# Large expert lane of a mixture-of-experts layer: plain fp32 matmuls and a ring of twelve weight slices in place of rounded halves and eight places

**Profiler page.** The page is one execution under the profiler, slowest core; times in us unless marked ns, Lnnn a source line. Parts: engine busy times, 40 slices in busy tenths (PEclk is TensorE's granted clock), DMA queues, the critical chain, the costliest instruction groups (busy, mean ns, idle before and its releaser), DMA issues. The chain is left out here.

```text
span 1631.2 us, 26890 instructions
## 1 busy us (share of the span) xinstructions
PE 1459.3 (89%) x10225; PEld 961.5 (59%) x10225; DVE 992.1 (61%) x1314; ACT 668.4 (41%) x733; POOL 279.6 (17%) x242
## 2 busy tenths in 40 slices
PE   4999988788997479999999999999999999999991
PEld 4898853587754355665564664665655655646650
DVE  3589876845342775665664674665656656656744
ACT  4444344221213245454453463462553544534520
POOL 3003303403002021121120220211211201202200
PEclk9999997687998579999999999999999999999995
DMA  4222001000101569999999999999999999999976
GB/s 136 78 78 89 28 1 62 2 4 3 67 1 63 224 233 410 421 421 421 421 413 400 423 413 415 413 411 421 411 401 421 414 402 420 416 407 421 401 327 263
DMA packets 86195, 455.81 MB, mean 279 GB/s; under 512 B 13413, under 2 KB 27806, under 8 KB 36882
## 3 DMA queue, kind: packets, MB, share of 16 engines
q1 hardware_dynamic: 77808, 437.99, 66.4%
q0 software_dynamic: 7392, 16.79, 2.7%
q10 hardware_dynamic: 930, 0.10, 0.0%
HBM read 447.23 MB, written 16.78 MB: 284 GB/s over the span
## 5 line engine op out<-in xcount | busy, mean ns | idle before, releaser
L2258 DVE TENSOR_TENSOR weights_lo<-weights_raw,weights_hi 128x2048 fp32r<-128x2048 f32 x192 | 430.3, 2288 | 145.8 <-ACT weights_hi L2185 144.0
L2185 ACT ACTIVATE weights_hi<-weights_raw 128x2048 fp32r<-128x2048 f32 x192 | 357.9, 1906 | 45.4 <-DMA weights_raw<-in_exp_w_down 31.4
L2085 PE MATMUL bank<-weights_hi,gathered_parts 128*128 128x512 f32 x1024 | 256.8, 393 | 3.0 <-DVE gathered_parts L2265 3.0
L2105 PE MATMUL bank<-weights_raw,gathered_small 128*64 128x512 f32 x1024 | 230.3, 597 | 0.0
L2085 PEld LDWEIGHTS bank<-weights_hi,gathered_parts 128*128 128x128 f32 x1024 | 192.1, 189 | 52.3 <-issue 9.4
L2027 POOL TENSOR_TENSOR small<-small 128x1 f32<-128x1 f32 x48 | 54.8, 1141 | 824.6 <-DVE out_rows L2354 581.4
L2085 PE MATMUL bank<-weights_hi,activation_parts 128*128 128x512 f32 x512 | 137.2, 411 | 21.5 <-ACT weights_hi L2185 21.2
L2105 PEld LDWEIGHTS bank<-weights_raw,gathered_small 128*64 128x64 f32 x1024 | 69.2, 137 | 129.4 <-issue 125.6
L2085 PE MATMUL bank<-weights_lo,gathered_parts 128*128 128x512 f32 x512 | 137.6, 391 | 0.0
L2085 PEld LDWEIGHTS bank<-weights_hi,activation_parts 128*128 128x128 f32 x512 | 93.6, 192 | 54.8 <-ACT weights_hi L2185 30.6
L2105 PE MATMUL bank<-weights_raw,activation_small 128*64 128x512 f32 x512 | 120.4, 602 | 0.0
(11 more groups left out here) (455 smaller groups left out, 2089.9 us busy)
## 6 DMA issues: line engine op xcount, KB each, us to landing
weights_raw<-in_exp_w_gu SPq DMA_DIRECT2D x256, 1024.0 KB, 12.5
weights_raw<-in_exp_w_down SPq DMA_DIRECT2D x128, 1024.0 KB, 12.8
ring<-in_w_in SPq DMA_DIRECT2D x13, 1024.0 KB, 5.2
weights_raw<-y_rows SPq DMA_DIRECT2D x16, 512.0 KB, 9.9
w<-in_w_out SPq DMA_DIRECT2D x4, 1024.0 KB, 6.9
h<-in_x SPq DMA_DIRECT2D x4, 512.0 KB, 5.1
xn_rows<-xh SPq DMA_DIRECT2D x4, 512.0 KB, 2.6
out<-h SPq DMA_DIRECT2D x4, 512.0 KB, 5.8
```

The costliest lines, as they stand in the source:

```text
L2085: mm = MM(o[:, :], stationary, w[:, q, c0 + j * 512:c0 + (j + 1) * 512], start=first, stop=False)
L2105: mm = MM(o[SB * i:SB * (i + 1), :], stationary, w[:, 512 * i:512 * (i + 1)], start=first, stop=False)
L2185: C(w_hi[:, s % 4, :], raw8[:, j, :], ACT.Copy).then_inc(hi_ok, 1)
L2258: V.tensor_tensor(w_lo[:, s % 4, :], raw8[:, j, :], w_hi[:, s % 4, :].bitcast(F32), ALU.subtract).then_inc(lo_ok, 1)
```

**Starting point.**

| what | value |
| --- | --- |
| time, median of 3 runs | 1633.38 us (1631.7 to 1633.6) |
| the profiled execution's own time | 1632.91 us |
| span of the profile | 1631.2 us |
| granted TensorE clock, mean over the span | 0.939 of full speed |
| TensorE matmul busy | 1459.3 us (89%) |
| VectorE busy | 992.1 us (61%) |
| ScalarE busy | 668.4 us (41%) |
| splits on VectorE, L2258, x192 | 430.3 us, mean 2288 ns |
| splits on ScalarE, L2185, x192 | 357.9 us, mean 1906 ns |
| fp32 matmul records elsewhere in the kernel, L830, 128x512, x128 | 58.5 us, mean 601 ns |
| lane B's fp32 matmul records, L2105, x1536 | 597 and 602 ns mean |
| expert weights loaded, 384 slices | 1024 KB each, 12.5 to 12.8 us from issue to landing |
| transfer rate in the expert loop, by the slices of the span | 400 to 423 GB/s |

**Task.**

```python
def expert_block(args):                       # xblk: 128 rows of one expert
    xblk, e = args
    hgu = xblk @ w_gu[e] + b_gu[e]            # 128x1024 @ 1024x2048
    glu = jnp.minimum(hgu[:, :1024], 7.0)
    lin = jnp.clip(hgu[:, 1024:], -7.0, 7.0)
    act = (lin + 1.0) * glu * jax.nn.sigmoid(1.702 * glu)
    return act @ w_dn[e] + b_dn[e]            # 128x1024 @ 1024x1024
yb = lax.map(expert_block, (xb, blk_e)).reshape(n_rows, D)
y = jax.ops.segment_sum(yb * row_g[:, None], row_tok, num_segments=n_tok + 1)[:n_tok]
```

**Modification.** Lane A multiplies the loaded slices in plain fp32, as lane B does. The copies `weights_hi` and `weights_lo` are gone, with the split of the rows and activations and their semaphores. The room of one of them holds four more places for loaded slices, so that a ring of twelve takes all 24 slices of an iteration in turn. One semaphore, `used`, counts slices that TensorE has used and releases the place for the next load. The one-hot row `who` for the bias products is written after a wait for the small lane's output of the iteration before.

```diff
@@ memory
-    m.xg_a = at("gathered_parts", arena + 64 * K, 2 * KD * P, F32R)
-    m.act_a = at("activation_parts", arena + 72 * K, 2 * KD * P, F32R)
+    m.xg_a = at("gathered", arena + 64 * K, KD * P)
+    m.act_a = at("activation", arena + 72 * K, KD * P)
...
-    m.w_hi = at("weights_hi", arena + 96 * K, 4 * 2048, F32R)
-    m.w_lo = at("weights_lo", arena + 128 * K, 4 * 2048, F32R)
+    m.raw_more = at("weights_raw_more", arena + 96 * K, 4 * 2048)
@@ experts
+    NS, NC_RING = 24, 12
+    ring = [raw8[:, j, :] for j in range(8)] + [m.raw_more[:, 2048 * j:2048 * (j + 1)] for j in range(4)]
@@ sync: loads of one iteration
-                for j in range(8):
-                    sp.wait_ge(hi_ok, at + (j + 1))
-                    sp.wait_ge(lo_ok, at + (j + 1))
-                    sp.dma_start(raw8[:, j, :], gu(eB, j)).then_inc(m.raw_in[j], 16)
-                for j in range(4):
-                    sp.wait_ge(b_used, at + (j + 1))
-                    sp.dma_start(pair(j), dn(eA, j)).then_inc(m.raw_in[j], 16)
...
+                for c in range(KD, NS):
+                    sp.wait_ge(used, at + (c + 1))
+                    to = ring[c % NC_RING]
+                    if c < 2 * KD:
+                        load = sp.dma_start(to, gu(eB, c - KD))
...
+                    load.then_inc(m.raw_in[c % NC_RING], 16)
@@ tensor
-            def three(outs, stationary, k0, s, before):
-                n = 512 * len(outs)
-                tiles = [(k0 + u, u * n) for u in range(2048 // n)]
-                pe.wait_ge(hi_ok, before + (s + 1))
-                for k, c in tiles:
-                    passes(outs, stationary[0][:, k, :], w_hi, c, s % 4, first=(k == 0))
-                    passes(outs, stationary[1][:, k, :], w_hi, c, s % 4)
-                pe.wait_ge(lo_ok, before + (s + 1))
-                for k, c in tiles:
-                    mm = passes(outs, stationary[0][:, k, :], w_lo, c, s % 4)
-                mm.then_inc(a_used, 1)
+            def weights(c, b):
+                pe.wait_ge(m.raw_in[c % NC_RING], b * 32 + 16 * (c // NC_RING + 1))
+                return ring[c % NC_RING]
+
+            def hidden(k, b):
+                w = weights(k, b)
+                for j in range(4):
+                    mm = MM(bank[j][:, :], xgA[:, k, :], w[:, j * 512:(j + 1) * 512], start=(k == 0), stop=False)
+                mm.then_inc(used, 1)
+
+            def down(i, b):
+                w = weights(2 * KD + i, b)
+                for u in range(2):
+                    for j in range(2):
+                        mm = MM(bank[j][:, :], actA[:, 2 * i + u, :], w[:, 1024 * u + j * 512:1024 * u + (j + 1) * 512],
+                                start=(i == 0 and u == 0), stop=False)
+                mm.then_inc(used, 1)
...
-            pe.sem_inc(a_used, 4)
+            pe.sem_inc(used, NC_RING)
@@ scalar
-            def high_part(s, b, at):
-                j, k = (s, 16) if s < KD else (s - KD, 48)
-                act.wait_ge(m.raw_in[j], b * 48 + k)
-                act.wait_ge(a_used, at + (s + 1))
-                C(w_hi[:, s % 4, :], raw8[:, j, :], ACT.Copy).then_inc(hi_ok, 1)
@@ vector
-            def low_part(s, at):
-                j = s if s < KD else s - KD
-                dve.wait_ge(hi_ok, at + (s + 1))
-                V.tensor_tensor(w_lo[:, s % 4, :], raw8[:, j, :], w_hi[:, s % 4, :].bitcast(F32),
-                                ALU.subtract).then_inc(lo_ok, 1)
...
+                dve.wait_ge(yB_ok, b + 1)
                 for i, w in enumerate((P, SB)):
...
-                for s in range(4, KD):
-                    low_part(s, at)
```

More of the change, by code:

```diff
@@ L1743, in route @@
     first_ok = sem("first_expert_known")
-    m.raw_in = [sem(f"weights_loaded{k}") for k in range(8)]
+    m.raw_in = [sem(f"weights_loaded{k}") for k in range(12)]
     m.raw8 = m.raw[:, :].rearrange("p (k n) -> p k n", k=8)
@@ L1905, in experts @@
     bank, ident, h3, raw8 = m.bank, m.ident, m.h3, m.raw8
[L1906 to L1911, removed]
+    NS, NC_RING = 24, 12
+    ring = [raw8[:, j, :] for j in range(8)] + [m.raw_more[:, 2048 * j:2048 * (j + 1)] for j in range(4)]
+    xgA, actA = (x[:, :].rearrange("p (k s) -> p k s", k=KD) for x in (m.xg_a, m.act_a))
     yA, yB = m.y_a, m.y_b
@@ L1930, in experts @@
     sem = m.sem
-    hi_ok, lo_ok, a_used, b_used = (sem(n) for n in (
-        "weights_hi_ready", "weights_lo_ready", "split_weights_used", "plain_weights_used"))
+    used = sem("weights_used")
     ready, ids_ok, gates_ok, who_ok, idx_ok, scatA, scatB = (sem(n) for n in (
@@ L1935, in experts @@
     rowsA_in, rowsB_in, xA_up, xB_up = (sem(n) for n in ("rows_loaded", "small_rows_loaded", "rowsT_up", "small_rowsT_up"))
-    xA_hi, xA_lo, xB_ok = (sem(n) for n in ("rowsT_hi_ready", "rowsT_lo_ready", "small_rowsT_ready"))
-    hA_up, gluA, linA, sigA, midA, actA_ok, actA_up, actA_hi, actA_lo, yA_up, yA_ok = (sem(n) for n in (
+    xA_ok, xB_ok = (sem(n) for n in ("rowsT_ready", "small_rowsT_ready"))
+    hA_up, gluA, linA, sigA, midA, actA_ok, actA_up, actAT, yA_up, yA_ok = (sem(n) for n in (
         "hidden_up", "glu_ready", "linear_ready", "sigmoid_ready", "linear_times_glu_ready", "activation_ready",
-        "activationT_up", "activationT_hi_ready", "activationT_lo_ready", "out_rows_up", "out_rows_ready"))
+        "activationT_up", "activationT_ready", "out_rows_up", "out_rows_ready"))
     hB_up, gluB, linB, sigB, midB, actB_ok, actB_up, actBT, yB_up, yB_ok = (sem(n) for n in (
@@ L1958, in every_other, with pair @@
         return x[:, at:at + 2 * P - 1:2]
-    def pair(j):
-        return raw8[:, j, :].rearrange("p (k n) -> p k n", k=2)
+    def pair(x):
+        return x.rearrange("p (k n) -> p k n", k=2)
     with nc.Block() as block:
@@ L1972, in rest @@
                 eB = sp.value_load(m.eint[0:1, bass.ds(b + NIT, 1)], min_val=0, max_val=NE - 1)
-                for j in range(8):
-                    sp.wait_ge(hi_ok, at + (j + 1))
-                    sp.wait_ge(lo_ok, at + (j + 1))
-                    sp.dma_start(raw8[:, j, :], gu(eB, j)).then_inc(m.raw_in[j], 16)
-                for j in range(4):
-                    sp.wait_ge(b_used, at + (j + 1))
-                    sp.dma_start(pair(j), dn(eA, j)).then_inc(m.raw_in[j], 16)
-                for j in range(4, 8):
-                    sp.wait_ge(b_used, at + (j + 1))
-                    sp.dma_start(pair(j), dn(eB, j - 4)).then_inc(m.raw_in[j], 16)
+                for c in range(KD, NS):
[3 more added lines that the diff above has]
+                        load = sp.dma_start(to, gu(eB, c - KD))
+                    elif c < 2 * KD + 4:
+                        load = sp.dma_start(pair(to), dn(eA, c - 2 * KD))
+                    else:
+                        load = sp.dma_start(pair(to), dn(eB, c - 2 * KD - 4))
+                    load.then_inc(m.raw_in[c % NC_RING], 16)
             with sp.Fori(0, last) as b:
@@ L1986, in _ @@
                 eN = sp.value_load(m.eint[0:1, bass.ds(b + 1, 1)], min_val=0, max_val=NE - 1)
[L1987 to L1993, removed]
+                for c in range(KD):
+                    sp.wait_ge(used, b * NS + (NS + c + 1))
+                    sp.dma_start(ring[c], gu(eN, c)).then_inc(m.raw_in[c], 16)
             rest(last, last * NS)
@@ L2112, in small_hidden @@
                 q, c = small(k)
-                pe.wait_ge(m.raw_in[k], b * 48 + 32)
-                sides(bank[4], xgB[:, q, c], raw8[:, k, 0:1024], first=(k == 0))
-                sides(bank[5], xgB[:, q, c], raw8[:, k, 1024:2048], first=(k == 0)).then_inc(b_used, 1)
+                w = weights(KD + k, b)
+                sides(bank[4], xgB[:, q, c], w[:, 0:1024], first=(k == 0))
+                sides(bank[5], xgB[:, q, c], w[:, 1024:2048], first=(k == 0)).then_inc(used, 1)
             def small_out(j, b):
-                pe.wait_ge(m.raw_in[4 + j], b * 48 + 48)
+                w = weights(2 * KD + 4 + j, b)
                 for u in range(2):
                     q, c = small(2 * j + u)
-                    mm = sides(bank[7], actB[:, q, c], raw8[:, 4 + j, 1024 * u:1024 * (u + 1)], first=(j == 0 and u == 0))
-                mm.then_inc(b_used, 1)
+                    mm = sides(bank[7], actB[:, q, c], w[:, 1024 * u:1024 * (u + 1)], first=(j == 0 and u == 0))
+                mm.then_inc(used, 1)
             def add_bias(o, j):
@@ L2137, in _ @@
             with pe.Fori(0, last + 1) as b:
-                pe.wait_ge(xA_hi, b * 2 + 2)
-                pe.wait_ge(xA_lo, b * 2 + 2)
+                pe.wait_ge(xA_ok, b * 2 + 2)
                 pe.wait_ge(xB_ok, b + 1)
                 pe.wait_ge(yA_ok, b * 2 + 2)
-                for s in range(KD):
-                    three(bank[0:4], xgA, s, s, b * NS)
-                pe.wait_ge(who_ok, b + 1)
+                for k in range(KD):
+                    hidden(k, b)
+                pe.wait_ge(who_ok, b * 2 + 2)
                 for j in (0, 2, 1, 3):
@@ L2155, in _ @@
```

(47 more changed lines are left out.)

**Effect.** New time over old: 1.0507, so slower.

| | before | after |
| --- | --- | --- |
| time, median of 4 runs | 1632.54 us (1631.25 to 1633.6) | 1715.09 us (1712.76 to 1717.79) |
| ratio, 95% interval | | 1.0507 (1.0488 to 1.0525), slower |
| span of the profile | 1631.2 us | 1711.0 us |
| granted TensorE clock over the span | 0.939 | 0.953 |
| VectorE busy | 992.1 us | 523.1 us |

The change made the kernel 82.5 us slower, although it took 469 us of work from VectorE and 349 us from ScalarE. The same bytes are moved: 455.8 MB in both profiles.

A forecast was written before the change was run, and what follows sets the result against it. TensorE was taken to bind the expert loop at 69.0 us an iteration instead of 63.2. Sixteen iterations add 93 us and an earlier start saves 3: 1633 + 93 - 3 = 1723 us, range 1700 to 1742 us.

The forecast's parts named there:

- That two limits lay close together, and the transfers would drop out: Expert loop: DMA busy 0.99, TensorE 61.94 of 64 us; afterwards transfers, fitting 63.2 us, no longer fill a 69.0 us iteration.
- That the work taken from ScalarE and VectorE sat beside the critical work: Expert loop: the splits removed from ScalarE and VectorE were beside the critical work; lane A's TensorE time changes on the path.
- the bare passes: Lane A on TensorE before the change: fp32r passes without waits, 0.227 us each, 32.7 us an iteration.
- The size of the fp32 term: Lane A after: 48 fp32 matmuls, two records of 0.436 us each, 41.8 us against 37.2 us with waits before.
- The rest of the iteration: Expert loop: biases, lane B and transposes stay as they were, 64.4 - 37.2 = 27.2 us.
- The period: Expert loop: one iteration of lanes A and B takes 69.0 us after, bound by TensorE, against an average 63.2 us.
- The loop as a whole: Sixteen iterations of the expert loop cost 16 x (69.0 - 63.2) = 93 us more.
- The clock near 1.0: Expert loop: granted TensorE clock near 1.0 after, since TensorE has no more idle stretches there.
- The start 3 us earlier: Start of the expert loop: the first iteration begins some 3 us earlier, not waiting for the split rows.
- That twelve places hide the uneven use: Ring of loaded slices in the expert loop: twelve places hide the uneven use; no separate size given.
- The way to not slower: Expert loop: long-run fp32 matmuls step closer than 0.436 us, transfers bind again at 63 us, about 1630 us; same 0.02.

**Why the prediction was right: the fp32 products are longer than three rounded passes, and TensorE sets the iteration.**

The forecast was 1723 us, in a range of 1700 to 1742 us; 1715.09 us was measured, against 1632.54 us before.

**The main cause.** Lane A's 48 fp32 matmuls of 128x512 take 0.862 us each on TensorE, 41.4 us an iteration. Three fp32r passes of the same product take 3 x 0.227 = 0.68 us, and lane A had 34.5 us in all with its waits for splits, when transfers didn't disturb it. TensorE's part of an iteration grew from 61.5 us, the iteration of the old kernel with half of each load cut, to 68.5 us. Before, the transfers held a steady iteration at about 63.3 us, so they covered 1.8 us of these 7. Over the whole loop the three profiles have 985.9 us (old kernel, loads cut), 1011.2 us (old kernel) and 1097.2 us (changed kernel): TensorE's own time grew by 111 us, waits for transfers had taken 25 us of that before, and 86 us are left. This is shown from both sides: with 12 of the 48 matmuls and 10 of 24 MB of loads taken away from the changed kernel, an iteration fell by 10.3 us and the time to 1548.0 us; with the loads alone cut it stayed at 68.48 us and 1716.3 us; with the 12 matmuls alone left out it came down to about 63.3 us, where TensorE waited for loads, so 24 slices take that long by themselves. The Trainium skill, page "FP8 and Floating Point Precision", section "TensorE Precision Notes", says that true fp32 is four passes through the array; the trace comes close to it, 0.862 us for one fp32 matmul being 3.8 times the 0.227 us of one fp32r pass.

**That two limits lay close together, and the transfers would drop out.** Right. With the loads cut, the kernel before fell only from 1629.5 to 1607.8 us (61.5 us an iteration), so transfers were worth 1.8 us in a steady iteration and 1.6 us on the average. In the changed kernel the same bytes go at 385 instead of 407 to 421 GB/s, and nothing waits for them.

**That the work taken from ScalarE and VectorE sat beside the critical work.** Nearly right. VectorE lost 469 us of busy time and ScalarE 349 us. But the bare passes were put at 32.7 us for lane A, and the run of the old kernel with cut loads has 34.5 us: waits for the splits of the second product's slices cost about 1.7 us of TensorE's time an iteration. They were hidden, though, while the transfers held the iteration at 63.3 us. The sum of the prediction wasn't hurt, since it went by a traced iteration with its waits.

**The size of the fp32 term.** This is where most of the 8 us between forecast and result lie. One record was put at 0.436 us, from a run of 16 records; in an unbroken run of 64 it is 0.431 us, so lane A took 41.4 and not 41.8 us. The rows fit a start of about 0.1 us that a run pays once, which weighs more in 16 records than in 64: in the changed kernel 16 records take 6.97 us when they follow a bf16 product and 6.87 us when they follow transposes, and leaving out 12 matmuls, 24 records, saved 0.429 us for each record. The rest of the iteration was 27.07 and not 27.2 us; the forecast had read it from an iteration with a granted clock of 0.97. The period was 68.48 and not 69.0 us: 16 x 0.52 = 8.3 us less than forecast. The loop as a whole came to 86 us more instead of 93. That is 7 us less and not 8.3, since the first iteration took 70.3 us, with its start at a low clock, for which the forecast had no term.

**The clock near 1.0.** Right: 1.00 in the iterations after, and TensorE has no idle stretch in them. The exception is the start of the first one, 0.68 over 5.7 us, behind a wait of 13 us for the gathered rows.

**The start 3 us earlier.** Nearly right, 2.2 us: from the first transposes of rows to the first product it is 3.6 instead of 5.8 us. A wait of 2.98 us for the split rows is gone, and one of 0.77 us for lane B's rows stands in its place.

**That twelve places hide the uneven use.** The unevenness was hidden, but not by the number of places: with a ring of eight the changed kernel took 1717.7 us and had the same 68.48 us an iteration. Lane A uses a slice in 3.45 us and the transfers bring one in about 2.6 us (63.4 us for 24 when they bind), so by this reckoning even eight places are full when lane B begins to use one in about 1.75 us.

**The way to not slower.** It needed a closer step of the fp32 records in a long run. There is one, 0.431 against 0.436 us, worth 0.4 us an iteration where 5.8 were needed, from 69.0 to 63.2 us.

**What to carry to other kernels.**

Before trading passes for simpler code, multiply the new instruction's step, read from starts of the same shape elsewhere in the kernel, by its count, and compare it with the slack of the engine that it lands on; the hundreds of microseconds that other engines are freed of count only for the waits they caused (here about 1.7 us of TensorE's 61.5, and even these sat behind a transfer limit of 63.3). Two limits within 2 us of each other mean that an added 7 us costs only 5, and that taking away either one alone brings at most the small difference. A prefetch that starts full hides a limit for some iterations, so read the period late in the loop, and count the first iterations by themselves.

**What the runs showed of the hardware.**

- A busy share of the DMA engines near 1 isn't by itself a limit. After the change it reads 0.98 at 385 GB/s, and cutting the traffic to 0.66 and 228 GB/s changed nothing; where the transfers did bind, it read 1.01 at 422 GB/s. The rate and the time from issue to landing of 1 MB tell them apart: with slack 6.4 to 8.0 us with twelve places and 7.0 to 8.1 us with eight, 12.5 us in the kernel before with eight, and, with 12 of the 48 matmuls left out of the changed kernel and up to twelve loads under way, the view of issues has

```profile
weights_raw<-in_exp_w_gu SPq DMA_DIRECT2D x192, 1024.0 KB, 26.1
```

  The Trainium skill, page "Perfetto Trace Analysis", section "Identifying the Most-Contended Engine", says that occupancy misleads for the 16 DMA engines; these runs agree.
- An fp32 matmul has two records of 0.431 us. Two 64-row ones side by side, as in lane B, show 24 records in 5.30 us, 0.221 us each, so a pair takes 0.88 us, about as long as one 128-row matmul (0.86 us). No run here has a 64-row one without its partner.
- A short wait can cost more than itself, and it doesn't always. In the iteration before the change at 1150 us, the 1.87 us of idle time that ended at 1194.48 us was followed by a granted clock of 0.72 over 6 us (the lower level, 1.2 GHz, for about 4 us of it), and that iteration took 64.4 us; in the one from 1087 us the same wait left the clock at 1.00, and it took 63.3 us.

```profile
1194.00:1200.00 6.00, 5.52 (x19) 4.32 (x20) 4.57 (x3) 2.65 (x3) 0.00 (x0) 0.72 1.02 423
1128.00:1134.00 6.00, 3.94 (x16) 2.56 (x15) 5.48 (x7) 4.24 (x3) 0.00 (x0) 1.00 1.02 425
```

  The clock fell in this way in four of the sixteen iterations. Part of the loss came back: the iteration that followed the one of 64.4 us took 62.8 us, which fits that the transfers had gone on meanwhile. After the change there was no such wait, and no such fall in a steady iteration.
